# Two-layer diffusion trunk on eight cores: scores computed in step pairs, prompt attention moved among the latent units, last tails moved into the output projection

**Trace summary.** One profiled execution on the slowest core, in us unless ns is written; L12 is line 12 of the kernel. 1 busy time (PEld: TensorE's weight loads), 2 busy tenths in 40 slices (PEclk: granted clock), 3 DMA queues, 4 the chain that ended last, 5 costly groups with the idle time before them and its releaser, 6 DMA issues.

```text
span 2016.7 us, 35126 instructions; the slowest of 8 cores (2008.4 to 2016.7 us)
## 1 busy us (share of the span) xinstructions
PE 1890.5 (94%) x12973; PEld 933.9 (46%) x12973; DVE 892.3 (44%) x1413; ACT 1033.1 (51%) x1397; POOL 263.5 (13%) x444
## 2 busy tenths in 40 slices
PE   5799999999999998999999996799999999999997
PEld 0454555545555544545544543344444444444443
DVE  0345444422433330000011114577777677677775
ACT  1155455447777766777777761343343343344342
POOL 1311111030000000000000000132232132132130
PEclk8799999999999999999999996899999999999998
DMA  9834545269633243101010103011211220230211
GB/s 253 183 120 137 153 152 157 102 167 198 157 109 104 64 59 74 48 1 48 1 48 1 48 17 126 22 56 50 105 66 40 105 76 30 105 115 11 84 42 42
DMA packets 60806, 175.37 MB, mean 87 GB/s; under 512 B 14688, under 2 KB 23520, under 8 KB 56672
## 3 DMA queue, kind: packets, MB, share of 16 engines
q1 hardware_dynamic: 51760, 157.19, 24.4%
q0 software_dynamic: 8880, 15.93, 5.1%
HBM read 138.41 MB, written 50.62 MB: 94 GB/s over the span
## 4 chain that ended last, share of the span: by engine, by line
PE 82%; DVE 6%; ACT 3%; issue 3%; POOL 2%; SPq 1%; DMA 1%; another core or an unknown queue 0%; DVEq 0%; ACTq 0%; POOLq 0%
PE ps L655 41%; PE ps L814 15%; PE ps L797 11%; PE ps L800 8%; POOL sb_epsd L1269 1%; POOL sb_rstd L1271 1%; DVE sb_Oc L1125 1%; DVE sb_z L1259 1%; ACT sb_junk L898 1%; ACT sb_hT L919 1%; PE ps L785 1%; PE ps L878 1%; ACT sb_PT L951 1%; PE ps L670 1%; DVE sb_h1T L1205 1%
## 5 line engine op out<-in xcount | busy, mean ns | idle before, releaser
L951 ACT ACTIVATE sb_PT<-ps 128x1024 bf16<-128x1024 f32 x552 | 565.0, 1024 | 229.5 <-PE ps L800 221.8
L814 PE MATMUL ps<-sb_ckv_aug,sb_PT 128*128 128x129 bf16 x4416 | 344.2, 221 | 26.1 <-DVE sb_Oc L1125 15.6
L797 PE MATMUL ps<-sb_q,sb_ckvT 128*128 128x512 bf16 (+1 forms) x1120 | 334.0, 380 | 6.0 <-DMA sb_sa<-sa_d 3.6
L814 PEld LDWEIGHTS ps<-sb_ckv_aug,sb_PT 128*128 128x128 bf16 x4416 | 257.2, 98 | 153.2 <-issue 152.8
L655 PE MATMUL ps<-sb_h1T,sb_W_inc 128*128 128x512 bf16 x1280 | 282.8, 379 | 0.0
L1269 POOL TENSOR_SCALAR sb_epsd<-sb_ms 128x1 f32<-128x1 f32 (+1 forms) x150 | 66.9, 446 | 1508.1 <-ACT sb_junk L898 1506.1
L1125 DVE COPY sb_Oc<-ps 128x387 f32<-128x387 f32 (+1 forms) x64 | 27.8, 487 | 455.5 <-PE ps L814 455.5
L800 PE MATMUL ps<-sb_q,sb_kpeT 64*128 64x512 bf16 (+1 forms) x1120 | 218.7, 387 | 0.0
L898 ACT ACTIVATE sb_junk<-ps 128x1024 bf16<-128x1024 f32 (+2 forms) x160 | 106.9, 675 | 174.3 <-PE ps L655 174.3
L655 PEld LDWEIGHTS ps<-sb_h1T,sb_W_inc 128*128 128x128 bf16 x1280 | 124.0, 98 | 144.0
L800 PEld LDWEIGHTS ps<-sb_q,sb_kpeT 64*128 64x128 bf16 x1120 | 53.7, 93 | 237.7 <-issue 237.7
(11 more groups left out here) (142 smaller groups left out, 2002.5 us busy)
## 6 DMA issues: line engine op xcount, KB each, us to landing
sb_x<-xs SPq DMA_DIRECT2D x32, 512.0 KB, 10.1
sb_ada_s<-w_ada SPq DMA_DIRECT2D x32, 512.0 KB, 7.8
sa_d<-sb_sa SPq DMA_DIRECT2D x10, 1024.0 KB, 5.1
sb_sa<-sa_d SPq DMA_DIRECT2D x10, 1024.0 KB, 8.4
sb_ada_f<-w_ada SPq DMA_DIRECT2D x16, 512.0 KB, 14.8
sb_x3a<-xs SPq DMA_DIRECT2D x16, 512.0 KB, 6.0
sb_x3b<-xs SPq DMA_DIRECT2D x16, 512.0 KB, 5.3
ys<-sb_x3a SPq DMA_DIRECT2D x16, 512.0 KB, 3.8
```

Of the source, the lines that this page charges most:

```text
L797: e.matmul(S[:, h * 512 + c0:h * 512 + c0 + w], ckvT[:, j * 128:(j + 1) * 128], q_[:, h0 + h, p0:p0 + w], start=True, stop=False)
L814: ins = e.matmul(O_acc(n_), P_[:, c:c + 128], ckv_aug[:, j, 0:129], start=new and n_ % 3 == 0, stop=a["end"] and j == kt[-1][0], skip_grou ...
L951: e.activation(out=PT[:, a["sl"]], in_=SL[a["sl"]][:], func=AF.Exp, scale=SM_SCALE).then_inc(free[a["sl"]])
```

**Starting point.**

| | before |
|---|---|
| median of 3 runs | 2025.86 us (2021.71 to 2260.89) |
| profiled execution | 2017.81 us, span 2016.7 us |
| TensorE (PE) busy | 1890.5 us, 94% |
| ScalarE (ACT) busy | 1033.1 us, 51% |
| VectorE (DVE) busy | 892.3 us, 44% |
| exponentials | 552, 1024 ns each |
| first and last latent-key product | 434.7 and 1229.8 us |

**Computes.**

```python
def mla_attend(q_nope, q_pe, k_nope, k_pe, v):
    ...
    s = (jnp.einsum('bqhd,bkhd->bhqk', qn, k_nope, preferred_element_type=jnp.float32)
         + jnp.einsum('bqhr,bkr->bhqk', qp, k_pe, preferred_element_type=jnp.float32))
    p = jax.nn.softmax(s * sm_scale, axis=-1).astype(v.dtype)
    return jnp.einsum('bhqk,bkhd->bqhd', p, v)
...
    mixed = jnp.concatenate([o_a * jax.nn.silu(gate_a), o_b * jax.nn.silu(gate_b)], axis=-1)
    return mixed @ w_out, ckv, k_pe
```

**Modification.** Scores are now issued for two steps at once, ahead of the value products of the two steps before. In the second step of such a pair the rope products come before the latent-key products. The exponentials write to four buffers in place of two. The prompts become four units of two steps (one step for each pair of heads, all four heads accumulated together), and they stand behind the first four latent units. Their queries and gates stay in SBUF and are neither stored nor loaded again. Their result goes to a buffer of its own. The tail of the last latent unit is issued between the first products of stage three, whose first block is transposed tile by tile. The score slots are numbers 1 and 2 of the four PSUM slots, and the buffers of stage three are laid out in another order.

```diff
-    units = [dict(block(b), hp=hp, seq=0, nt=4, steps=N_CACHED) for b in range(N_SB) for hp in range(2)]
-    units += [dict(block(N_SB + sq // 2), hp=hp, seq=sq % 2, nt=2, steps=1) for sq in range(P_SEQ) for hp in range(2)]
...
+    units = []
+    for b in range(N_SB):
+        for hp in range(2):
+            units.append(dict(block(b), hp=hp, seq=0, steps=N_CACHED))
+            if b < 2:
+                units.append(dict(block(N_SB + b), hp=0, seq=hp, steps=2))
...
             i, u, jk = flat[f]
-            sl = f % 2
-            stage("s", {"s%d" % sl: 1}, i=i, jk=jk, sl=sl, sn=n["s%d" % sl], first=jk == 0 and u["hp"] == 0 and u["seq"] == 0,
-                  **{k: u[k] for k in ("b", "sample", "hp", "seq", "key0")})
+            sl = s_slots[f % 2]
+            stage("s", {"s%d" % sl: 1}, f=f, i=i, jk=jk, sl=sl, sn=n["s%d" % sl], first=jk == 0 and u["hp"] == 0 and u["seq"] == 0,
+                  hp=u["hp"] if u["sample"] else jk, **{k: u[k] for k in ("b", "sample", "seq", "key0")})
...
     for f, (i, u, jk) in enumerate(flat):
         last = jk == u["steps"] - 1
-        sl = f % 2
-        stage("pv", {"unit": 1} if last else {}, i=i, jk=jk, sl=sl, sn=n["s%d" % sl] - 1, end=last, **u)
+        if f % 2 == 0:
+            scores(f + 2)
+            scores(f + 3)
+        stage("pv", {"unit": 1} if last else {}, f=f, i=i, jk=jk, sl=s_slots[f % 2], sn=f // 2 + s_before[f % 2], end=last, **u)
         tail(f)
         if last:
             stage("o", {"o": 1}, i=i, **u)
-            long = u["sample"] and units[i + 1]["sample"]
-            gap = (4, 7, 9) if long else (1, 2, 2)
-            fin = u["hp"] == 1 and (u["sample"] or u["seq"] == 1)
+            gap = (2, 4, 5) if u["sample"] and u["b"] < 2 else (5, 7, 9)
+            fin = u["hp"] == 1 or u["seq"] == 1
             later.setdefault(f + gap[0], []).append(("ot", i, u, 0, False))
-            later.setdefault(f + gap[1], []).append(("ov", i, u, 0, fin and not u["sample"]))
-            if u["sample"]:
-                later.setdefault(f + gap[2], []).append(("ov", i, u, 1, fin))
-        scores(f + 2)
-        if f == 10:
+            later.setdefault(f + gap[1], []).append(("ov", i, u, 0, False))
+            later.setdefault(f + gap[2], []).append(("ov", i, u, 1, fin))
...
-    for f in sorted(later):
-        tail(f)
-    stage("end2")
...
+    rest = sorted(later)
...
+    def trans3t(t):
+        stage("trans3t", slot=True, t=t, **block(0))
+        return [(plan[-1]["sl"], plan[-1]["sn"] + 1)]
...
-    rot[0] = 0
-    stage("begin3")
+    rot[0] = s_slots[0]
+    a0 = out1(0, 0)
+    tail(rest[0])
+    a1 = out1(0, 1)
+    a20 = out2(a0)
+    tail(rest[1])
+    a2 = out1(0, 2, o_end=n["o"])
+    a21 = out2(a1)
+    tail(rest[2])
+    stage("end2")
+    a3 = out1(0, 3, m_end=n["m"])
+    out3(a20)
+    t0 = trans3t(0)
+    a22 = out2(a2)
+    out3(a21)
+    t1 = trans3t(1)
+    a23 = out2(a3)
+    out3(a22)
+    v = [vals(0, 0, t0)]
+    t2 = trans3t(2)
+    out3(a23)
+    v.append(vals(0, 1, t1))
+    vnorm(v[0])
+    t3 = trans3t(3)
+    v.append(vals(0, 2, t2))
+    vnorm(v[1])
+    v.append(vals(0, 3, t3))
...
-        PT = at("PT", [128, 2, D], BF16)
+        PT = at("PT", [128, 4, D], BF16)
...
-                    for sl, v in a["sa_sl"]:
-                        e.wait_ge(free[sl], v)
-                    e.dma_start(out=sa_d[b], in_=sa[:, b % 2]).then_inc(sa_out[b % 2], 16)
-                    for sl, v in a["q_sl"]:
-                        e.wait_ge(free[sl], v)
-                    e.wait_ge(q_ok, 2 * min(b + 1, N_SB))
-                    e.dma_start(out=q_d[b], in_=qb[:, b % 2]).then_inc(q_out[b % 2], 16)
+                    if a["sample"]:
+                        for sl, v in a["sa_sl"]:
+                            e.wait_ge(free[sl], v)
+                        e.dma_start(out=sa_d[b], in_=sa[:, b % 2]).then_inc(sa_out[b % 2], 16)
+                        for sl, v in a["q_sl"]:
+                            e.wait_ge(free[sl], v)
+                        e.wait_ge(q_ok, 2 * (b + 1))
+                        e.dma_start(out=q_d[b], in_=qb[:, b % 2]).then_inc(q_out[b % 2], 16)
...
+                    if a["sample"]:
+                        e.dma_start(out=mix_d[b, :, 0:4, :], in_=mixa[:, b % 2]).then_inc(mixa_out[b % 2], 16)
+                    else:
+                        e.dma_start(out=mix_d[b, :, 0:4, :], in_=mixb[:, b % 2]).then_inc(mixp_out, 16)
...
                 elif k == "s":
-                    if a["first"]:
+                    if a["first"] and a["sample"]:
                         e.wait_ge(q2_in[a["b"] % 2], 32 * (a["b"] // 2 + 1))
-                    q_, h0, p0 = q2[:, a["b"] % 2], 2 * a["hp"], a["seq"] * 256
+                    q_ = q2[:, a["b"] % 2] if a["sample"] else qb[:, a["b"] % 2]
+                    h0, p0 = 2 * a["hp"], a["seq"] * 256
                     kt = [(a["jk"], 0, 512)] if a["sample"] else [(a["key0"] + 2 * a["seq"] + i, i * 256, 256) for i in range(2)]
-                    for j, c0, w in kt:
-                        for h in range(2):
-                            e.matmul(S[:, h * 512 + c0:h * 512 + c0 + w], ckvT[:, j * 128:(j + 1) * 128], q_[:, h0 + h, p0:p0 + w],
-                                     start=True, stop=False)
-                        for h in range(2):
-                            ins = e.matmul(S[:, h * 512 + c0:h * 512 + c0 + w], kpeT[h * 64:(h + 1) * 64, j * 128:(j + 1) * 128],
-                                           q_[h * 64:(h + 1) * 64, 4 + a["hp"], p0:p0 + w], start=False, stop=True)
+                    rope_first = a["f"] % 2 == 1
+                    for n_, (j, c0, w) in enumerate(kt):
+                        for rope in (rope_first, not rope_first):
+                            for h in range(2):
+                                out = S[:, h * 512 + c0:h * 512 + c0 + w]
+                                if rope:
+                                    ins = e.matmul(out, kpeT[h * 64:(h + 1) * 64, j * 128:(j + 1) * 128],
+                                                   q_[h * 64:(h + 1) * 64, 4 + a["hp"], p0:p0 + w], start=rope_first, stop=not rope_first)
+                                else:
+                                    ins = e.matmul(out, ckvT[:, j * 128:(j + 1) * 128], q_[:, h0 + h, p0:p0 + w], start=not rope_first,
+                                                   stop=rope_first)
                     ins.then_inc(done)
                 elif k == "pv":
                     e.wait_ge(free[a["sl"]], a["sn"] + 1)
                     if a["jk"] == 0 and a["o"]:
                         e.wait_ge(free_o, a["o"])
-                    P_ = PT[:, a["sl"]]
-                    nt = a["nt"]
+                    P_ = PT[:, a["f"] % 4]
                     kt = [(a["jk"], 0)] if a["sample"] else [(a["key0"] + 2 * a["seq"] + i, i * 256) for i in range(2)]
+                    nt, n0 = (4, 0) if a["sample"] else (2, 4 * a["jk"])
...
+                        c = 2 * a["hp"] + h
+                        e.wait_ge(q2_in[p], 32 * (a["b"] // 2 + 1))
+                        if a["b"] >= 2:
+                            e.wait_ge(mixa_out[p], 16 * (a["b"] // 2))
+                        e.tensor_tensor(out=mixa[:, p, c, :], in0=misc[:, 0:512], in1=sa2[:, p, c, :], op=ALU.mult).then_inc(free_m)
                     else:
                         c0 = a["seq"] * 256
-                        e.tensor_tensor(out=mixa[:, b % 2, 2 * hp:2 * hp + 2, c0:c0 + 256], in0=misc[:, 0:512].rearrange("p (h c) -> p h c", h=2),
-                                        in1=sa2[:, b % 2, 2 * hp:2 * hp + 2, c0:c0 + 256], op=ALU.mult).then_inc(free_m)
+                        e.wait_ge(mixb_out[p], 16 * (N_BLOCKS // 2))
+                        e.tensor_tensor(out=mixb[:, p, 2 * h:2 * h + 2, c0:c0 + 256], in0=misc[:, 0:512].rearrange("p (h c) -> p h c", h=2),
+                                        in1=sa[:, p, 2 * h:2 * h + 2, c0:c0 + 256], op=ALU.mult).then_inc(free_m)
```

More of the change, by code:

```diff
@@ L28 @@
 ARENA, ARENA_END = 16512, 229344
+S_SLOTS = (1, 2)
 def block(b):
@@ L68, in pooled @@
         for p in range(2):
-            stage("pool", {"p": 1}, slot=True, p=p, u_sl=u_sl[2 * b:2 * b + 3], g_sl=sb_sl[2 * b:2 * b + 2], **block(b))
+            stage("pool", {"p": 1}, slot=True, p=p, u_sl=u_sl[2 * b:2 * b + (3 if b + 1 < N_SB else 2)], g_sl=sb_sl[2 * b:2 * b + 2], **block(b))
     stage("setup")
@@ L100, in make_plan @@
             pooled(b - 1, u_sl, sb_sl)
+        p_sl = spots("pool", 2)
         for p in range(2, 4):
@@ L105, in make_plan @@
             trans1(b + 1)
+        else:
+            pooled(b, u_sl, sb_sl)
         for p in range(4):
             stage("q", {"q": 1}, slot=True, p=p, qt_sl=spots("qt", 1), fold_sl=spots("foldq", 1), **B)
-        stage("store1", {"st": 1}, sa_sl=spots("gate", 4)[:2], q_sl=spots("q", 4), p_sl=spots("pool", 2), **B)
-    pooled(N_BLOCKS - 1, u_sl, sb_sl)
-    stage("end1", p_sl=spots("pool", 2))
```

(140 more changed lines are left out.)

18 lines of the change are left out of this document (8 added, 10 removed).

**Outcome.** Faster: a run takes 5.4% less time than it did.

The changed kernel takes 1916.4 us (median of 4 runs, lowest 1913.43, highest 2040.18). In the highest one the cores of one die showed a lower granted clock (0.90 to 0.92), and all ratios here are of runs without such a disturbance. Against the kernel before, the ratio is 0.9464, 95% interval 0.9432 to 0.9497: 5.4% faster, about 108 us (102 to 115).

The account below looks back on a forecast made before the run. TensorE was taken to bound the kernel where the change acts, with slack on ScalarE. 2026 - 57 (row switches) - 9 (unit ends) - 32 (border) = 1928, taken as 1933 us for imperfect overlap; range 1908 to 1962.

Parts of the forecast that it names:

- the allowance for the exponentials: Latent attention: the sum of 1928 us was taken as 1933 for imperfect overlap with the exponentials.
- the waits at unit ends: Unit ends: value products waited 12.4 us for the accumulators' copy; 1.6 us of scores now stand in front: minus 9 us.
- the border: Between 1203 and 1280 us, TensorE busy 46 of 77 us: 45 us expected in place of 77, minus 32 us.
- fewer changes between 128-row and 64-row weights: Latent attention: two switches per two steps, each about 0.1 us; about 0.21 us less for each of 272 pairs, 57 us.
- The forecast rival: Latent attention: TensorE and ScalarE take turns, 3.15 us a pair, adding 144 us, about 2130 us; slower by over 2%: 0.02.
- the doubt whether a second pair of rope products would show its own weight load: Latent attention: the second rope pair may not hide its weight load, which could shrink the 57 us gain.
- the prompts in their new place: Prompt steps move from the border into busy stretches, where they cost some 14 us.
- a chain of normalisation, transposes and values that stays: Border: a chain of normalisation, transposes and first values stays, within the 45 us expected there.
- Leaving out the spills: Prompt spills left out: gains nothing, as the first stage waits little for stores.

**Why the prediction came near, and which of its steps failed.**

The forecast was 1933 us (1908 to 1962), 93 us less than 2026 and clearly faster. Measured were 1916.4 us, inside the range, at a ratio of 0.9464 (0.9432 to 0.9497), some 108 us less. The mechanisms are those forecast; the allowance for the exponentials failed, the waits at unit ends were sized too small, and the border came out near its size because two errors cancelled.

**Main cause, as forecast: fewer changes between 128-row and 64-row weights, about 58 of the 108 us.** The prediction read 0.1 us of idle array on each side of the 64-row rope products and expected 0.21 us less per pair of steps, 57 us in 272 pairs. The pair went from 2.63 to 2.41 us: 272 x 0.215 = 58 us. With the scores still issued in pairs, but both steps in the same order (four changes per pair), the pair took 2.63 us again and the ratio rose to 0.976. With the rope products on all 128 rows, the gaps vanished at both sides: two latent-key products took 0.44 us in place of 0.52, and four rope products 0.86 us, 0.215 each, while operands, groups and semaphores stayed the same. So neither the pairing nor the change of operand is the cause, but the height of the weights or what goes with it. The gap does not grow with the columns: where the products have 256 of them, in the prompt steps, two latent-key products take 0.31 us and the rope pair behind them 0.22, again 0.1 us each above the 0.21 and 0.11 that their columns need. The Trainium skill states, in "TensorEngine Tiling (Array Packing)", Tiling Modes, that a change of tiling mode, not merely of tile, drains the engine. The traces here agree, with 0.08 to 0.12 us at each change, and none between two pairs of 64-row products. No run has a single 64-row product without its neighbour beside it, so the height itself and the running of two side by side are not told apart.

**The step that failed: 5 us added for imperfect overlap with the exponentials (1928 to 1933).** In its place nothing was lost: TensorE waited 7.2 us for exponentials over the attention, against 10.5 us before and 5.8 us in the kernel before without its prompts, and ScalarE rested 0.48 us in each pair. By the spread of 5.8 to 10.5 us, the 3 us less are not told from nothing. The forecast rival, TensorE and ScalarE taking turns at 3.15 us a pair, did not appear, and neither did the doubt whether a second pair of rope products would show its own weight load: four products took 0.54 us, just twice 0.213 plus one change.

**Waits at unit ends: right in kind, too small in size.** Minus 9 us was forecast. The wait for the copy of the accumulators was 13.2 us before, at 15 changes from one latent unit to the next, and none of it is left there: minus 13. With the pairing kept and only the order put back it stayed away as well. That the scores standing in front cover the copy is read from their place and not shown by a run of its own.

**The border of the stages: near in size, by two errors that cancel.** Forecast were 32 us net, with 14 us for the prompts in their new place. The forecast counted the border from 1203 us on, but the last latent value products end at 1196.85, and the 6 us between, with prompt steps in them, stayed unpriced. Leaving the prompt attention out of the kernel before made it 35 us faster (ratio 0.9825, 0.9782 to 0.9867): that is what its eight steps cost at the end, where waits for VectorE of 1.1 us and more stood between them and once one of 3.6 us for a load, at a granted clock of 0.50 to 0.74. Among latent units they cost not 14 but about 21 us, since each of the four prompt units brings two waits with it, 5.9 us in all. So the move is worth about 14 us. Giving the changed kernel its old border back cost some 19 us (0.956 against 0.9464; 16.7 us by the trace). Together some 33 us, with an uncertainty of about 11. One step failed in kind: the prediction counted on a chain of normalisation, transposes and values that stays. Its largest wait, 9.4 us for the normalised rows, gave way to single waits of 1.1 and 3.1 us, and the first gate product came 39.1 us after the first output product, where it was 46.3 us before and 46.9 with the old border put back.

**Leaving out the spills: nothing, as forecast.** The first score starts at 434.7 us in the kernel before, and at 438.0, 434.7, 434.6 and 431.6 us in the four kernels that leave the spills out, so no gain is seen. The second layer beyond its first gate products took 726.2 and 726.4 us.

The sum is -58 (row changes), -13 (waits at unit ends), -14 (prompts' move) and -19 (border), which makes -104 us, where the ratio gives -108 and the profiled executions -102. The prompts' cost at the end and the border have intervals of 7 to 9 us to each side, so that so close an agreement is chance. Of the 15 us by which the forecast fell short, 5 are the allowance for the exponentials and 4 the waits at unit ends; the rest is within the intervals.

**What to carry to other kernels.**

Where products on 64 rows alternate with products on 128 rows, read the starts: a pair of 512-column products that should take 0.22 us and takes 0.33, behind two that take 0.53 in place of 0.43, pays for the change twice. Here, with one pair at a time, the two concurrent half-height products with both changes cost what two full-height ones would (0.43 us), and only grouping four of them made the tiling pay. Turn the order round in every other step, so that the short products of neighbours touch, and check from the slack of the engine behind the scores that it can follow.

Small units with a serial chain between two engines don't belong at the end of a long stage: the same prompt steps cost 35 us there (27 to 44) and about 21 us among long units. When pricing such a move, count the waits that the small units bring to their new place, and let the old stretch begin where the last long work ends.

**What was not expected of the hardware.**

Undoing the border cost more than idle time. While the last tail waited for VectorE, the granted clock stood at 0.50, the level of 1.2 GHz, and it stayed there from 1155.77 to 1160 us, when the output products already ran without a gap; from 1162 us on it was 1.00. The 64 output products took 16.46 us in a row, where a group of 16 takes 3.45 us by its starts at a clock of 1.00 in the changed kernel, so 64 about 14 us. So a stretch of short waits also makes the dense work right behind it slower, here by about 2.5 us.
